# Layout and order of the first loads of a diffusion-backbone kernel: prompt tokens by tile, queue by need, keys and values by chunk, modulation steps spread out

## The edit

1. `xP` lies in memory tile by tile, and so does `RP` on the chip: a tile of a partition is one run of 16 KB where it was eight of 2 KB. `xS` has a second copy `xT`, in three tiles, used for the first modulation.
2. The holds on `kv`, `wqa`, `wqb` are gone. The second prompt tile is issued by GpSimd right behind `kv`, in the same queue; `xT` and `xH` follow on SyncE once `wqa` has landed.
3. Keys and values of a prompt tile are one step: for each of the eight chunks, two key and four value matmuls into six banks, where each bank was filled over all eight chunks in turn.
4. The queries go by half of the heads first (both tiles with `wqa`, then with `wqb`).
5. The eight modulation steps of section B stand at positions 2, 6, 10, ... 30 of its main work, where they stood at 20, 21.5, 23, ... 30.5.

```diff
-    for t in range(2):
-        o += [("q", 0, t, m) for m in range(8)] + [("prep0", 1, t)]
+    for h in range(2):
+        o += [("q", 0, t, m) for t in range(2) for m in range(4 * h, 4 * h + 4)] + [("prep0", 1, h)]
...
-    adas = [(20 + 1.5 * i, ("ada", 0, 2 + i // 2, i % 2)) for i in range(8)]
+    adas = [(2 + 4 * i, ("ada", 0, 2 + i // 2, i % 2)) for i in range(8)]
...
-HOLD = {"kv": ("ada", 0, 1, 0), "wqa": ("ada", 0, 1, 1), "wqb": ("ada", 0, 1, 1)}
...
-        if p in HOLD:
-            n = max(n, steps.index(HOLD[p]))
...
-    xP = dI("xP", [128, 8, 1024])
+    xP = dI("xP", [128, 2, 8, 512])
     xS = dI("xS", [128, 8, 1056])
+    xT = dI("xT", [128, 3, 8, 352])
...
-    RP = sb("RP", [8, 1024], F32)
+    RP = sb("RP", [2, 8, 512], F32)
...
-            elif kind == "k":
+            elif kind == "k" and step[3] == 0:
+
                 _, s, t, m = step
                 a0, tw = TILES[0][t]
                 slot = weights("kv")
-                b = banks.fill(q, bank("lin"), step, (k_set, step), (k_copy, step))
+                keys = [("k", 0, t, m) for m in range(2)]
+                vals = [("v", 0, blk) for blk in range(4 * t, 4 * t + 4)]
+                kb = [banks.fill(q, bank("lin"), x, (k_set, x), (k_copy, x)) for x in keys]
+                vb = [banks.fill(q, bank("lin"), x, (v_set, x), (v_copy, x)) for x in vals]
                 for kc in range(8):
                     q.wait_ge(prep_h, (0, "qkv", t, kc))
-                    i = pe.matmul(ps[:, b, 0:tw], slot[:, kc, m * 128:(m + 1) * 128], H[0][:, kc, a0:a0 + tw], start=kc == 0, stop=kc == 7)
-                i.then_inc(*k_mm.on(step))
...
+                    for m, x in enumerate(keys):
+                        i = pe.matmul(ps[:, kb[m], 0:tw], slot[:, kc, m * 128:(m + 1) * 128], H[0][:, kc, a0:a0 + tw], start=kc == 0, stop=kc == 7)
+                        if kc == 7:
+                            i.then_inc(*k_mm.on(x))
+                    for j, x in enumerate(vals):
+                        c0 = x[2] * 128
+                        i = pe.matmul(ps[:, vb[j], 0:256], H[0][:, kc, c0:c0 + 128], slot[:, kc, 256:512], start=kc == 0, stop=kc == 7)
+                        if kc == 7:
+                            i.then_inc(*v_mm.on(x))
...
-                act.activation(H[s][:, c, a0:a0 + tw], R[s][:, c, a0:a0 + tw], ...)
+                act.activation(H[s][:, c, a0:a0 + tw], RP[:, t, c, :] if s == 0 else XT[:, t, c, :], ...)
...
                 p = step[1]
-                if p in HOLD:
-                    q.wait_ge(DONE["ada"], HOLD[p])
                 if BEFORE[p] is not None:
                     last = LAST_USE[BEFORE[p]]
                     q.wait_ge(DONE[last[0]], last)
                 pool.dma_start(out=RING[SLOT[p]], in_=W[PIDX[p.split(".")[0]]]).then_inc(*w_in[SLOT[p]].on(p, 16))
+                if p == "kv":
+                    pool.dma_start(out=RP[:, 1, :, :], in_=xP[:, 1, :, :]).then_inc(*xp_in[1].on("x", 16))
...
-        for t, (a0, tw) in enumerate(TILES[0]):
-            if t == 1:
-                q.wait_ge(ada_mm, ("ada", 0, 1, 1))
-            sp.dma_start(out=RP[:, :, a0:a0 + tw], in_=xP[:, :, a0:a0 + tw]).then_inc(*xp_in[t].on("x", 16))
-        q.wait_ge(xp_in[1], "x")
-        for t, (a0, tw) in enumerate(TILES[1]):
-            sp.dma_start(out=R[1][:, :, a0:a0 + tw], in_=xS[:, :, a0:a0 + tw]).then_inc(*xs_in[t].on("x", 16))
+        sp.dma_start(out=RP[:, 0, :, :], in_=xP[:, 0, :, :]).then_inc(*xp_in[0].on("x", 16))
+        q.wait_ge(w_in[SLOT["wqa"]], "wqa")
+        for t in range(3):
+            sp.dma_start(out=XT[:, t, :, :], in_=xT[:, t, :, :]).then_inc(*xs_in[t].on("x", 16))
         sp.dma_start(out=XH, in_=xH).then_inc(*xh_in.on("x", 16))
         q.wait_ge(k_copy, ("k", 0, 1, 1))
         sp.dma_start(out=kPo, in_=KOUT).then_inc(*k_out.on("k", 16))
```

More of the change, by code:

```diff
@@ L397, in view @@
         return ap
-    R = [RP, view(0, [8, 1056], F32)]
+    RS = view(0, [8, 1056], F32)
+    XT = view(0, [3, 8, 352], F32)
     X0 = RS_BYTES
@@ L434, in cf, with res @@
         return COEF[:, sub, cond, k, c:c + 1]
+    def res(s, c, a0, tw):
+        return RP[:, a0 // 512, c, 0:tw] if s == 0 else RS[:, c, a0:a0 + tw]
     def z_of(key, c):
@@ L441, in z_of @@
         a0, tw = tiles(s, stage)[t]
-        return R[s][:, c, a0:a0 + tw]
+        return res(s, c, a0, tw)
     def width(key):
@@ L554, in pe_program @@
-                i.then_inc(*k_mm.on(step))
-            elif kind == "v":
+                    for m, x in enumerate(keys):
[7 more added lines that the diff above has]
+                            i.then_inc(*v_mm.on(x))
+            elif kind == "v" and step[1] == 1:
@@ L557, in pe_program @@
                 _, s, blk = step
                 slot = weights("kv")
[L559 to L562, removed]
-                else:
[L564 to L570, removed]
+                b = banks.fill(q, bank("lin"), step, (v_set, step))
@@ L571, in pe_program @@
+                if blk in (0, 1, 10, 11):
+                    q.wait_ge(prep_h, ("halo", 7))
+                    src, c0 = HH, (0, 128, 256, 384)[(0, 1, 10, 11).index(blk)]
+                else:
+                    q.wait_ge(prep_h, (1, "qkv", 2, 7))
+                    src, c0 = H[1], 16 + (blk - 2) * 128
                 for kc in range(8):
@@ L728, in act_program @@
                 for c in range(8):
-                    act.activation(H[s][:, c, a0:a0 + tw], R[s][:, c, a0:a0 + tw], AF.Identity, bias=cf(0, s, 1, c), scale=cf(0, s, 0, c)).then_inc(*prep_h.on((s, "qkv", t, c)))
+                    act.activation(H[s][:, c, a0:a0 + tw], RP[:, t, c, :] if s == 0 else XT[:, t, c, :], AF.Identity, bias=cf(0, s, 1, c), scale=cf(0, s, 0, c)).then_inc(*prep_h.on((s, "qkv", t, c)))
             elif kind == "preph":
@@ L972, in dve_program @@
                 a0, tw = tiles(s, stage)[t]
-                r = R[s][:, m, a0:a0 + tw]
+                r = res(s, m, a0, tw)
                 sub = {"wo": 0, "mlp0": 1, "pw2": 2, "mlp1": 3}[stage]
@@ L1125, in sp_program @@
         q.wait_ge(pv_mm, ("pv", 1, len(KEYS[1]) - 1))
-        sp.dma_start(out=R[1], in_=xS).then_inc(*xr_in.on("x", 16))
+        sp.dma_start(out=RS, in_=xS).then_inc(*xr_in.on("x", 16))
         for s, t in ((0, 0), (0, 1), (1, 0), (1, 2), (1, 3)):
@@ L1131, in sp_program @@
                 q.wait_ge(fin_set, (s, "mlp1", t, c + 1))
-                sp.dma_start(out=(yP, yS)[s][:, c:c + 2, d0:d0 + tw], in_=R[s][:, c:c + 2, a0:a0 + tw]).then_inc(*y_out[s].on((t, c), 16))
+                sp.dma_start(out=(yP, yS)[s][:, c:c + 2, d0:d0 + tw], in_=res(s, slice(c, c + 2), a0, tw)).then_inc(*y_out[s].on((t, c), 16))
         q.wait_ge(y_out[0], (1, 6))
@@ L1246 @@
         mk = np.stack([tri_prev, tri_next, tri_prev * vl, tri_next * vr], 1)
-        in_maps.append({"W": Wall, "xP": np.ascontiguousarray(xp), "xS": np.ascontiguousarray(xs), "xH": np.ascontiguousarray(xh),
+        in_maps.append({"W": Wall, "xP": np.ascontiguousarray(xp.reshape(128, 8, 2, 512).transpose(0, 2, 1, 3)),
+                        "xS": np.ascontiguousarray(xs), "xT": np.ascontiguousarray(xs.reshape(128, 8, 3, 352).transpose(0, 2, 1, 3)), "xH": np.ascontiguousarray(xh),
                         "cT": np.ascontiguousarray(ct), "vecs": v, "kctx": np.ascontiguousarray(kctx),
```

## The program it belongs to

```python
for i in range(DEPTH):                                   # DEPTH = 2, D = 1024
    sh1p, sc1p, g1p, sh2p, sc2p, g2p = modulation(c_ctx, ada_w[i], ada_b[i])
    sh1s, sc1s, g1s, sh2s, sc2s, g2s = modulation(c, ada_w[i], ada_b[i])
    hp, hs = modulate(yp, sh1p, sc1p), modulate(ys, sh1s, sc1s)
    if i % 2 == 0:
        qp, kp, vp = qkv_project(hp, attn_w_qkv[j])      # kp, vp are outputs too
        op = context_attention(qp, kp, vp, attn_sink[j]) @ attn_w_o[j]
        qs, ks_, vs = qkv_project(hs, attn_w_qkv[j])
        qs, ks_ = apply_axial_rope(qs, ...), apply_axial_rope(ks_, ...)
        os_ = latent_window_attention(qs, ks_, vs, cache_k, cache_v, attn_sink[j]) @ attn_w_o[j]
    else:
        op, os_ = conformer_conv(hp, *cw), conformer_conv(hs, *cw)
    yp, ys = post_norm_update(yp, op, g1p, ...), post_norm_update(ys, os_, g1s, ...)
    yp = post_norm_update(yp, sq_relu_mlp(modulate(yp, sh2p, sc2p), *mw), g2p, ...)
    ys = post_norm_update(ys, sq_relu_mlp(modulate(ys, sh2s, sc2s), *mw), g2s, ...)
```

## Baseline

| | us |
|---|---|
| time, median of 3 runs | 1723.01 (1721.77 to 1723.23) |
| profiled execution, its own time | 1729.26 |
| its span on the slowest core | 1727.4 (cores 1700.4 to 1727.4) |
| TensorE matmul busy | 1544.9 (89%) |
| VectorE, ScalarE, GpSimd busy | 696.0, 781.7, 311.9 |
| DMA queue 0 (weights), share of 16 engines' span | 40.2% |
| granted TensorE clock, mean of that core | 0.957 |

### One profiled run, no edit

How to read it: one execution, slowest core, us unless ns; L and a number is a source line. 1 busy time by engine, 2 the same in 40 slices (tenths; PEclk the granted TensorE clock), 3 DMA queues, 4 the chain that set the end, 5 groups by cost and what they waited for, 6 DMA issues and landing times.

```text
span 1727.4 us, 33166 instructions; the slowest of 8 cores (1700.4 to 1727.4 us)
## 1 busy us (share of the span) xinstructions
PE 1544.9 (89%) x12360; PEld 756.3 (44%) x12360; DVE 696.0 (40%) x1257; ACT 781.7 (45%) x1281; POOL 311.9 (18%) x478
## 2 busy tenths in 40 slices
PE   0499698799998999999898999999998999999995
PEld 0144334133333554555555556556444444444444
DVE  0036445334443485542151573552041554342217
ACT  0356325544545164713333546732423446742355
POOL 1017533100000153400011032320010124100001
PEclk9899887689999999999999999999999999999998
DMA  9861944033872744955224252342433332564302
GB/s 173 169 219 17 160 79 67 1 50 50 129 109 32 174 68 66 161 99 83 42 50 82 43 94 54 66 81 50 76 68 58 74 73 56 119 139 78 74 1 98
DMA packets 28218, 146.06 MB, mean 85 GB/s; under 512 B 2464, under 2 KB 8096, under 8 KB 13216
## 3 DMA queue, kind: packets, MB, share of 16 engines
q0 software_dynamic: 16416, 116.79, 40.2%
q1 hardware_dynamic: 11648, 27.16, 4.8%
HBM read 250.25 MB, written 10.49 MB: 151 GB/s over the span
## 4 chain that ended last, share of the span: by engine, by line
PE 77%; ACT 7%; DMA 6%; issue 5%; DVE 4%; POOL 1%; ACTq 0%; DVEq 0%; POOLq 0%; SPq 0%
PE ps L655 32%; PE ps L665 21%; PE ps L688 7%; PE ps L710 4%; DMA RING<-W 4%; DMA RP<-xP 2%; PE ps L678 2%; PE ps L611 2%; PE ps L676 2%; PE ps L636 2%; PE ps L592 2%; PE ps L582 2%; ACT ARENA L754 2%; ACT ps L778 1%; PE ps L638 1%
## 5 line engine op out<-in xcount | busy, mean ns | idle before, releaser
L655 PE MATMUL ps<-ARENA,RING 128*128 128x512 bf16 (+2 forms) x2368 | 475.2, 355 | 4.5 <-ACT ARENA L780 1.8
L655 PEld LDWEIGHTS ps<-ARENA,RING 128*128 128x128 bf16 x2368 | 229.2, 98 | 233.9 <-issue 31.5
L665 PE MATMUL ps<-HP,RING 128*128 128x512 bf16 x1024 | 247.5, 392 | 2.7 <-DVE ARENA L967 2.7
L665 PE MATMUL ps<-HS,RING 128*128 128x352 bf16 (+1 forms) x1280 | 236.2, 340 | 6.5 <-ACT ARENA L780 4.3
L1060 POOL DMA_DIRECT2D RING<-W x111 | 60.7, 548 | 971.3 <-PE ps L655 382.7
L778 ACT ACTIVATE ps<-ps,VEC 128x512 f32<-128x512 f32 (+1 forms) x224 | 134.6, 601 | 221.1 <-PE ps L665 219.3
L986 DVE SCALAR_TENSOR_TENSOR ARENA<-ps,COEF,ARENA 128x352 f32<-128x352 f32 (+2 forms) x208 | 128.8, 631 | 237.8 <-PE ps L655 237.4
L986 DVE SCALAR_TENSOR_TENSOR RP<-ps,COEF,RP 128x512 f32<-128x512 f32 x160 | 119.1, 749 | 178.3 <-PE ps L655 178.0
L665 PEld LDWEIGHTS ps<-HS,RING 128*128 128x128 bf16 x1280 | 123.1, 98 | 113.7 <-issue 14.2
L754 ACT ACTIVATE ARENA<-ps 128x1024 bf16<-128x1024 f32 (+1 forms) x132 | 119.4, 905 | 100.2 <-PE ps L611 99.9
L665 PEld LDWEIGHTS ps<-HP,RING 128*128 128x128 bf16 x1024 | 97.0, 100 | 130.9 <-issue 40.6
(11 more groups left out here) (105 smaller groups left out, 1662.1 us busy)
## 6 DMA issues: line engine op xcount, KB each, us to landing
RING<-W POOLq DMA_DIRECT2D x111, 1024.0 KB, 9.1
ARENA<-xS SPq DMA_DIRECT2D x3, 1408.0 KB, 14.3
ARENA<-xS SPq DMA_DIRECT2D x1, 4224.0 KB, 21.4
RP<-xP SPq DMA_DIRECT2D x2, 2048.0 KB, 48.7
yP<-RP SPq DMA_DIRECT2D x8, 512.0 KB, 6.4
ARENA<-xH SPq DMA_DIRECT2D x1, 2048.0 KB, 19.8
yS<-ARENA SPq DMA_DIRECT2D x4, 512.0 KB, 2.8
yS<-ARENA SPq DMA_DIRECT2D x8, 256.0 KB, 2.2
```

Of the source, the lines that this page charges most:

```text
L655: i = pe.matmul(ps[:, b, 0:tw], slot[:, kc, m % 4 * 128:(m % 4 + 1) * 128], src[:, kc, c0:c0 + tw], start=kc == 0, stop=kc == 7)
L665: i = pe.matmul(ps[:, b, 0:tw], slot[:, kc, m % 4 * 128:(m % 4 + 1) * 128], H[s][:, kc, a0:a0 + tw], start=kc == 0, stop=kc == 7)
```

## Expected

The prediction took the kernel as bound by its loads up to 59 us and by TensorE after section B. It summed 20 (earlier head) + 13 (waits) + 2 (lower clock) = 35 us faster, 1688 us, range 1674 to 1703.

## Timing with the edit

Change in run time: -1.7%.

The changed kernel takes 1694.33 us (median; 1691.26 to 1698.6) beside 1723.12 us before: the ratio is 0.9834, 95% interval 0.981 to 0.9857, so 28.8 us or 1.7% less. The forecast was 1688 us, range 1674 to 1703.

A forecast was written before the change was run, and what follows sets the result against it.

The forecast's parts named there:

- The modulation steps: In section B: spreading them out saves 13 of 14.9 us of waits for pieces, plus 2 for lower-clock matmuls.
- The first key matmul: In the head: needs four modulation pieces, `kv` and the first tile, 5.2 + 2.1 MB; at 43 us, was 59.
- The end of the queries: Head: keys and values, some 12 us a tile, end near 68, not 92; queries keep 27.6 us; 24 us earlier.
- The start of section B: After the queries: could come 24 us earlier, less 4 that may be lost, leaving 20 us.
- a remote case of tables after 120 us: Strongest way to a slower time: late rotary tables, modulation steps stall each time, about 1730 us; chance of slower 0.02.
- deduction of 4 us: Before section B: 4 us off because latent tokens, halo, outputs and rotary tables must arrive about 25 us earlier.
- Everything later keeps its length: After section B: all work is bound by TensorE and keeps its length, so no gain or loss there.

## Review

### Why the forecast held its range and overstated the gain

The forecast was 35 us faster, 1688 us; measured were 28.8 us, 1694.3. The main cause of the gain is the spread of the eight modulation steps over the prompt's attention: put alone into the kernel before, it gave a ratio of 0.9904 (1703.0 us, with 1721.6 measured beside it). The second part is the earlier head, that is the first loads and all that follows them up to section B: with all of the change but the spread the ratio was 0.9939 (1709.4 us beside 1720.6). By the ratios these are 16.5 and 10.5 us and add up to 27 of the 28.8. The forecast had 15 and 20, so a part that was sized too small makes up for a little of one that was sized too large.

- **The modulation steps, forecast 15 us: right, slightly small.** The forecast took 14.9 us of waits for weight pieces, counted 13, and 2 for slower matmuls. With the spread alone, the time from the first rotary product to the first output projection matmul on core 1 fell from 103.8 us to 86.0, by 17.8. No wait for pieces was left, so all of the 14.9 us went; the other 2.9 fit the matmuls that had run at a lower clock between the waits (from 166 to 206 us the mean granted clock rose from 0.85 to 0.99).
- **The first key matmul, forecast at 43 us: came at 46.4.** The forecast divided the bytes that this matmul needs (five weight pieces and a tile of tokens, 7.34 MB) by 177 GB/s. The engines kept that rate: they moved 184 GB/s, 8.16 MB, from 2.0 to 46.4 us. But 0.8 MB of it was for others. The weight queue moved 5.90 MB where its five pieces are 5.24; next in it stands the second prompt tile, which landed at 53.5. The forecast counted no byte but those that were needed. (Its 177 GB/s rests on nine weight pieces issued by 78.8 us; the trace has them, the last three issued together at 38.0, but the rows that it cites do not show them.) The stretch on core 1 (last: granted clock, DMA share, GB/s), then its queues (packets, MB, share of 16 engines):

```profile
2.00:46.40 44.40, 4.17 (x128) 3.24 (x129) 2.33 (x12) 7.37 (x10) 4.98 (x10) 1.00 1.01 184
...
q0 software_dynamic: 760, 5.90, 82.6%
q1 hardware_dynamic: 432, 2.26, 18.0%
```

- **The end of the queries, forecast 24 us earlier: 25 measured, by two errors that cancel.** The keys started 3.4 us later than forecast, but keys and values took 20.4 us for both tiles where 12 us each were forecast: 12.0 for the first, with pauses, and 8.5 for the second, whose matmuls never waited for their input. The queries took their 27.8.
- **The start of section B, forecast 20 us earlier: this is the step that failed.** The forecast took off 4 us for latent tokens, halo, stores and rotary tables that must come earlier too. The first rotary product (VectorE's first work of section B) came only 8.7 us earlier, so 16 of the 25 us were lost on the way, in three parts. TensorE waited 4.3 us for the halo tokens, that is the neighbouring latent tokens. The first eight halo key matmuls took 5.5 us instead of 1.9, since each waited for ScalarE to modulate its chunk (5.7 us for the eight), which had been done ahead before the change. And over 8 us went by until the rotary tables were there. The tables share their room with the key and value copies, and are issued when these are stored. The stores came out of the compute 22 us earlier, then took 34.3 and 35.2 us to land instead of 17.0 and 16.0, while weight pieces took 40% of the engines beside them (4% before). With the tables loaded right behind the halo tokens and the copies kept elsewhere (two outputs of that kernel hold other numbers), the first rotary product came at 104.5 us where it was 113.0, the output projection at 189.3 where it was 199.4, and the kernel took 1685.8 us, 7 us less than the changed kernel by the ratios and 8.5 by medians. So the deduction of 4 us should have been about 14 (24 us less the 10.5 that the head brought alone), and the tables' wait is 7 to 10 of them. The forecast did name the way in which it could fail, outputs and tables late in shared queues, but as a remote case of tables after 120 us. They came at 112.9, and that was enough.
- **Layout against order.** Tiles in runs of 16 KB instead of 2 KB are what brings the first tile in time: alone they put the first key matmul at 48.2 us, where it was 59.3. Yet alone they made the kernel 0.24% faster, and taking them back out of the changed kernel left it at 1696.5 us, a ratio to before of 0.9859 beside 0.9834 with them, which the intervals do not part. Both kernels wait for the rotary tables after all. The same holds for the chunkwise keys and values: without them 0.9829. On the tile itself the runs are plain: with nothing else changed it took 56.2 us to land in 2 KB runs and 18.0 in 16 KB runs, and the share of the engines' time that went to its queue from 2 to 18 us rose from 12.7% to 44.1%, beside the same weight pieces. The Trainium skill, "DMA: Bandwidth & Descriptors", section "Queues, rings and completion order", says that each DMA engine takes turns between the queues it has work for, a packet at a time. The trace agrees: in those 16 us the tile's queue moved 0.58 MB in 493 packets with 2 KB runs and 2.18 MB in 412 packets with 16 KB runs, while the weight queue fell from 2.11 to 1.05 MB. No run here varied the packet otherwise.
- **Everything later keeps its length: held.** On core 3 the span fell 26.6 us, and the output projection came 24.7 us earlier (221.9 to 197.2), so that what follows it took 1486 us before and 1484 after. On core 1 what follows fell from 1501.5 to 1493.2 us: that core had been granted 0.79 of the clock from 226 to 300 us before the change, where core 3 had 0.95.

What stays open: whether weight pieces or the latent tokens ahead of them hold the halo tokens at 98 us. The DMA engines are full until then (0.99 from 80 to 98 us), from 60 to 98 us the weight queue had 42.4% of them and the token queue 57.1%, and no run took bytes away. Nor was a run made with only the holds on the weight pieces taken off, or with only the queries by half of the heads, so their shares of the 10.5 us are not known.

### What to carry to other kernels

Follow an earlier start to the next point where a transfer is needed, and ask of each transfer what it waits for before it is issued: here 25 us won at the queries were 9 at the next stage, and half of the loss was a table load that stood behind two stores that shared its room. Weight pieces for small side products belong where the DMA engines are idle: moving eight of them there was worth 16.5 us, and the whole reordering of the first loads 10.5. And a late first tile may hide slack behind it: repairing it is worth only what is left at the stage's last arrival.

### What the runs showed of the hardware

First, the same 2 MB tile, issued at the same 2.0 us, took 18.0 us to land when each partition was one run of 16 KB and 56.2 us when it was eight runs of 2 KB, with nothing else changed in the kernel before; with the changed order the pair was 18.1 and 50.1 us. The first weight piece paid for it: the modulation matmul on it started at 20.1 us instead of 13.8 (20.2 instead of 14.3 with the changed order). Second, two 1 MB stores behind 6.4 MB of token loads on one queue took 34 to 35 us to land where they took 16 to 17. The loads stood ahead of them in both cases; in the slow one the weight queue had 40.1% of the engines' time in that stretch, in the fast one 4.0%. So an issue that was earlier by 22 us became a landing that was earlier by about 5. Third, weight pieces that are read as f32 and written as bf16 count by what is written (over the kernel before, 250.25 MB were read from memory and 10.49 written, where the queues count 146.06 MB): with the engines full, stretches of pieces showed 149 to 183 GB/s, and the stretch from 80 to 98 us after the change, in which 5.12 of 5.67 MB were tokens and stores that are not narrowed, 315.
